# The first expert pair's rows from 0/1 products, and thirteen unread matmuls in the routing gap

**Trace summary.** How to read it: one execution, slowest core, us unless ns; L and a number is a source line. 1 busy time by engine, 2 the same in 40 slices (tenths; PEclk the granted TensorE clock), 3 DMA queues, 4 the chain that set the end, 5 groups by cost and what they waited for, 6 DMA issues and landing times.

```text
span 1504.4 us, 23232 instructions
## 1 busy us (share of the span) xinstructions
PE 1263.0 (84%) x8184; PEld 1113.6 (74%) x8184; DVE 1004.0 (67%) x1284; ACT 805.6 (54%) x875; POOL 172.9 (11%) x176
## 2 busy tenths in 40 slices
PE   6999999887199999999169999998853999999960
PEld 6999898787187777777169998988852877777750
DVE  3598534256288888887755984342662888888958
ACT  3544424133078888886326444241323888888851
POOL 5012322000600000000200122210002000000011
PEclk8999989798599999999579999997976999999985
DMA  9535321141679999997502223211416999999933
GB/s 267 194 113 154 102 88 57 60 168 42 216 285 389 388 386 399 387 387 295 183 24 63 74 83 101 88 57 60 168 56 229 375 391 388 392 389 388 400 125 137
DMA packets 124525, 321.52 MB, mean 214 GB/s; under 512 B 12058, under 2 KB 57824, under 8 KB 124320
## 3 DMA queue, kind: packets, MB, share of 16 engines
q1 hardware_dynamic: 102288, 248.02, 44.9%
q10 hardware_dynamic: 11728, 42.11, 7.6%
q0 software_dynamic: 10432, 30.36, 6.0%
HBM read 278.17 MB, written 42.31 MB: 213 GB/s over the span
## 4 chain that ended last, share of the span: by engine, by line
PE 51%; DVE 17%; issue 13%; ACT 9%; DVEq 4%; DMA 3%; ACTq 2%; POOL 1%; POOLq 0%; SPq 0%
PE ps L631 15%; PE ps L1058 9%; PE ps L897 7%; DVE ws L1960 5%; PE ps L1035 5%; PE ps L639 4%; ACT ws L1375 3%; DVE ws_more L1960 2%; PE ps L682 2%; DVEq L2086 1%; PE ps L1017 1%; PE ps L820 1%; DMA xd<-x,di 1%; POOL xd L563 1%; ACT L1446 1%
## 5 line engine op out<-in xcount | busy, mean ns | idle before, releaser
L631 PE MATMUL ps<-xsT,ws 128*128 128x260 f32 x2112 | 272.9, 293 | 7.6 <-DVE ws L1556 4.0
L631 PEld LDWEIGHTS ps<-xsT,ws 128*128 128x128 f32 x2112 | 268.3, 198 | 12.9 <-issue 7.3
L1035 PE MATMUL ps<-ws,XeT 128*128 128x512 f32 x1152 | 276.6, 396 | 0.7 <-DVE XeT L2096 0.7
L1035 PEld LDWEIGHTS ps<-ws,XeT 128*128 128x128 f32 x1152 | 215.7, 190 | 46.7 <-issue 1.1
L1960 DVE TENSOR_TENSOR ws<-raw,ws 128x1024 fp32r<-128x1024 f32 x128 | 152.4, 1221 | 14.6 <-ACT ws L1375 13.4
L1577 DVE TENSOR_TENSOR ws<-raw,ws 128x1024 fp32r<-128x1024 f32 x64 | 89.2, 1431 | 87.9 <-ACT ws L1121 86.4
L897 PE MATMUL ps<-ws,xsT 128*128 128x256 f32 (+1 forms) x960 | 128.6, 299 | 16.2 <-DVE xsT L1888 10.8
L1375 ACT ACTIVATE ws<-raw 128x1024 fp32r<-128x1024 f32 x128 | 129.7, 1056 | 22.2 <-PE ps L1058 15.6
L897 PEld LDWEIGHTS ps<-ws,xsT 128*128 128x128 f32 (+1 forms) x960 | 119.8, 186 | 23.4 <-issue 12.5
L1960 DVE TENSOR_TENSOR ws<-raw_a,ws 128x1024 fp32r<-128x1024 f32 x96 | 112.0, 1220 | 3.2 <-ACT ws L1375 3.1
L1375 ACT ACTIVATE ws<-raw_a 128x1024 fp32r<-128x1024 f32 x96 | 98.7, 1058 | 13.1 <-PE ps L1035 13.1
(11 more groups left out here) (365 smaller groups left out, 1818.5 us busy)
## 6 DMA issues: line engine op xcount, KB each, us to landing
raw<-in_exp_w_up SPq DMA_DIRECT2D x96, 512.0 KB, 8.4
raw<-in_exp_w_gate SPq DMA_DIRECT2D x64, 512.0 KB, 8.3
raw<-in_w_in SPq DMA_DIRECT2D x56, 512.0 KB, 5.7
raw_b<-in_exp_w_gate SPq DMA_DIRECT2D x48, 512.0 KB, 8.6
raw_a<-in_exp_w_down SPq DMA_DIRECT2D x48, 512.0 KB, 5.1
raw_b<-in_exp_w_down SPq DMA_DIRECT2D x48, 512.0 KB, 7.9
raw_a<-in_exp_w_up SPq DMA_DIRECT2D x32, 512.0 KB, 8.4
raw<-in_exp_w_down SPq DMA_DIRECT2D x32, 512.0 KB, 8.4
```

Source lines behind the costliest of these rows:

```text
L631: op = nc.tensor.matmul(ps[:, b + 2 * c + th, 0:HALF], w[a][:, k, c * P:(c + 1) * P], xsT[:, bb, 4 * half + k, th * HALF:(th + 1) * HALF], ...
L1035: op = nc.tensor.matmul(ps[:, 2 * e + m, :], XeT[:, bb, e, 2 * q + kk, :], w[a][:, kk, :], start=q + kk + i3 == 0, stop=q == 3 and kk == 1 ...
```

**Starting point.**

| | us |
|---|---|
| median of three runs | 1503.4 (1503.24 to 1504.12) |
| the profiled execution: its time, its span | 1506.27, 1504.4 |
| mean granted clock of TensorE | 0.904 of full |
| PE, DVE, ACT busy | 1263.0, 1004.0, 805.6 |

**Computes.**

```python
def _moe(x, router_w, router_b, wg, wu, wd):
    xt = x.reshape(Bn * T, D)
    logits = (xt @ router_w + router_b).astype(jnp.float32)
    probs = jax.nn.softmax(logits, axis=-1)
    pg = probs.reshape(-1, N_GROUPS, EXP_PER_GROUP)
    group_score = lax.top_k(pg, TOP_K)[0].sum(-1)
    g_sel = jnp.argmax(group_score, axis=-1)
    in_group = jnp.take_along_axis(pg, g_sel[:, None, None], axis=1)[:, 0]
    vals, idx = lax.top_k(in_group, TOP_K)
    gates = vals / vals.sum(-1, keepdims=True)
    ...
    h = jax.nn.silu(jnp.einsum('nd,edf->nef', xt, wg)) * jnp.einsum('nd,edf->nef', xt, wu)
    y = jnp.einsum('nef,efd->nd', h * combine[:, :, None].astype(h.dtype), wd)

# in _trunk, for each of the two layers
x = _layernorm(ALPHA * x + y_mix, ln1_g[l], ln1_b[l])
x = _layernorm(ALPHA * x + _moe(x, router_w, router_b, exp_w_gate[l], exp_w_up[l], exp_w_down[l]), ln2_g[l], ln2_b[l])
```

**Change tried.** For the first pair of each layer the rows no longer go through DRAM. VectorE writes a 0/1 matrix `chosen` (token by slot) for experts 0 and 1, into the space of Xe, and TensorE multiplies x by it in float32, which gives the transposed rows in PSUM directly. The scatter stays, for the other pairs; ScalarE's wait for it stands now ahead of the load of pair 1. TensorE also runs eleven matmuls of 512 columns after the logits and two after the slot counts, whose result nobody reads. Some semaphores are merged.

```diff
+    t["slot"] = np.broadcast_to(np.arange(SLOTS), (P, SLOTS))
...
+        chosen = Xe.rearrange("p e (t c) -> p e t c", c=SLOTS)[:, :, 0:TILES, :]
...
-                logits(4).then_inc(s["lg_ps"], 1)
-
+                logits(4).then_inc(s["routing_ps"], 1)
+
+                def keep_busy(times):
+
+                    for _ in range(times):
+                        nc.tensor.matmul(ps[:, 3, :], ident, table("dret"), start=True, stop=True, skip_group_check=True)
+
+                pe.wait_ge(pair_free[1], (l + 1) * PAIR_TURNS[1] + 1)
+                keep_busy(11)
...
-                pe.wait_ge(s["routed"], l + 1)
+                def first_pair():
+
+                    for e in range(2):
+                        wait_apart(pe, s["first_chosen"], l * 2 + e + 1)
+                        for k in range(KC):
+                            for t in range(TILES):
+                                r = rows_of(t)
+                                rows = x[0:r, t, :].rearrange("s (p k) -> s k p", k=KC)
+                                op = nc.tensor.matmul(ps[:, 2 * e + k // 4, (k % 4) * P:(k % 4) * P + SLOTS], rows[:, k, :],
+                                                      chosen[0:r, e, t, :], start=t == 0, stop=t == TILES - 1,
+                                                      skip_group_check=True)
+                        op.then_inc(s["xt_ps"], 1)
+                        pe.sem_inc(xe_loaded[e], 16)
+
                 for i in range(4):
                     pe.wait_ge(pair_free[i], (l + 1) * PAIR_TURNS[i] + 1)
+                keep_busy(2)
+                first_pair()
+                pe.wait_ge(s["routed"], l + 1)
                 most = pe.value_load(cnt_i[0:1, l:l + 1], min_val=0, max_val=TOK)
...
-                        n0 = pe.snap((before + rnd) * PAIRS)
-                        for e in range(2):
-                            turn_x(n0, e)
...
                             if not last:
                                 nxt, g1 = act.snap(n + 1), act.snap(g + 1)
+                                wait_apart(act, s["rows_out"], (l + 1) * (TILES * 32))
                                 for e in range(2):
                                     load_rows(g1, e)
...
-                        act.wait_ge(s["rows_out"], (l + 1) * (TILES * 32))
-                        for e in range(2):
-                            load_rows(0, e)
...
                 V.tensor_copy(posm[0:DEC_BATCH, 4, :], ps[0:DEC_BATCH, b, 64:80])
+                V.tensor_reduce(cnt[:, 0:1], ps[:, b, 80:96], AX.X, ALU.max)
+                TS(first_at[:], rt[:, 5, :, 0:2], float(PASSES * SLOTS), -float(PASSES * SLOTS), ALU.mult, ALU.add)
+                dve.drain()
+                free(dve, 0, 1)
+                TT(first_at[:], first_at[:], posm[:, :, 0:2], ALU.add)
+                dve.drain()
+
+                def choose():
+
+                    for e in range(2):
+                        TT(chosen[:, e], table("slot").unsqueeze(1).to_broadcast([P, TILES, SLOTS]),
+                           first_at[:, :, e:e + 1].to_broadcast([P, TILES, SLOTS]), ALU.is_equal).then_inc(s["first_chosen"], 1)
+                choose()
                 V.memset(keep_x[:], float(ALPHA))
```

More of the change, by code:

```diff
@@ L56 @@
               ("qdec", C_HEADS * P), ("kdec", C_HEADS), ("mean128", P), ("mean64", P), ("blockdiag", P),
-              ("before", P), ("ebase", N_EXPERTS), ("key4", 4), ("key16", 16), ("seqdelta", DEC_BATCH)]
+              ("before", P), ("ebase", N_EXPERTS), ("key4", 4), ("key16", 16), ("seqdelta", DEC_BATCH), ("slot", SLOTS)]
 TABLE_AT, _n = {}, 0
@@ L182, in build_program @@
         cnt = sb("cnt", [P, 8])
+        first_at = sb("first_at", [P, TILES, 2])
         cnt_i = sb("cnt_i", [P, DEPTH], i32)
@@ L286, in build_program @@
         ps = ctx.enter_context(nc.psum_tensor("ps", [P, 8, 512], f32))
-        SEMS = """waits_apart conv_loaded ident_loaded tables_loaded params_loaded zeroed params_ready small_in small_exp prob_exp lg_shifted x_tile_ready
+        SEMS = """waits_apart conv_loaded ident_loaded tables_loaded params_loaded zeroed params_ready exp_in exp_done x_tile_ready
           passes_known m_high m_low m_used w_high v_split e_used
@@ L293, in build_program @@
           k_sig q_silu v_b g_b k_ready clamped log_ab arg_ready e_ready qk_ready lev_ps lev_done
-          eb_ready p_ready tr_ps kT_sb ks_sb vx_ready kv_ps s_new ds_ps s_ready o_ps sq_sb ms_ps ms_root y_b y_a
+          eb_ready p_ready tr_ps kT_sb vx_ready kv_ps s_new ds_ps s_ready o_ps sq_sb ms_ps ms_root y_b y_a
           hg_out hg_in
-          rot_swapped rot_sin rot_k rot_q v_c g_c sc_ps sc_ready qd_ready cks_ps ctr_ps ckT_sb cks_sb cvx_ready ckv_ps cs_new
+          rot_swapped rot_sin rot_k rot_q v_c g_c sc_ps sc_ready cks_ps ctr_ps ckT_sb cks_sb cvx_ready ckv_ps cs_new
           cds_ps cs_ready co_ps co_sb cmean_ps cd_ready csq_sb cvar_ps cvar_root y_c cs_out cs_in
           y_high y_low mv_ready std_ready  ln_loaded w_out_ps ln1_done x1T_ps x1T_sb
-          lg_ps mask_ready pos_ps routed first_high first_low
-          blanked rows_out xt_ps xe_high xe_low silu_done h_done ht_ps ht_high ht_low
+          routing_ps mask_ready routed first_high first_low
+          blanked rows_out first_chosen xt_ps xe_high xe_low silu_done h_done ht_ps ht_high ht_low
           ye_sb out_rows got_scaled combined out_done
@@ L731, in _ @@
                 b = take(2, 1)
-                pe.wait_ge(s["ks_sb"], l + 1)
+                pe.wait_ge(s["kT_sb"], l + 1)
                 pe.wait_ge(s["vx_ready"], (l + 1) * 4)
@@ L827, in retained @@
                     pe.wait_ge(s["sc_ready"], l * 2 + j + 1)
-                    pe.wait_ge(s["qd_ready"], l * 2 + j + 1)
                     pe.wait_ge(s["cs_ready"], l * 2 + j + 1)
@@ L1000, in _ @@
                                               skip_group_check=True)
-                op.then_inc(s["pos_ps"], 1)
+                op.then_inc(s["routing_ps"], 1)
                 assert tuple(uses) == PAIR_TURNS, uses
                 assert unit[0] == MIX_UNITS
-                pe.wait_ge(s["routed"], l + 1)
+                def first_pair():
[10 more added lines that the diff above has]
+                        pe.sem_inc(xe_loaded[e], 16)
                 for i in range(4):
                     pe.wait_ge(pair_free[i], (l + 1) * PAIR_TURNS[i] + 1)
+                keep_busy(2)
+                first_pair()
+                pe.wait_ge(s["routed"], l + 1)
                 most = pe.value_load(cnt_i[0:1, l:l + 1], min_val=0, max_val=TOK)
@@ L1083, in _ @@
                         experts(PAIRS - 1, True)
+                        with pe.If(most > rnd * SLOTS + SLOTS):
+                            for e in range(2):
+                                turn_x(pe.snap((before + rnd + 1) * PAIRS), e)
         @block.scalar
@@ L1150, in _ @@
                 free(act, 0, 2)
-                act.wait_ge(s["small_in"], l + 1)
+                act.wait_ge(s["exp_in"], 2 * l + 1)
                 nc.scalar.activation(lamt[:, 0, :], lamt[:, 0, :], ACT.Exp)
@@ L1154, in _ @@
                 act.drain()
-                act.sem_inc(s["small_exp"], 1)
+                act.sem_inc(s["exp_done"], 1)
                 mixer_highs(3)
@@ L1269, in _ @@
                 act.drain()
-                act.sem_inc(s["ks_sb"], 1)
                 act.sem_inc(s["kT_sb"], 1)
@@ L1409, in _ @@
                 high(pair0, 2)
-                act.wait_ge(s["lg_shifted"], l + 1)
-                nc.scalar.activation(rt[:, 0], rt[:, 0], ACT.Exp).then_inc(s["prob_exp"], 1)
+                act.wait_ge(s["exp_in"], 2 * l + 2)
+                nc.scalar.activation(rt[:, 0], rt[:, 0], ACT.Exp).then_inc(s["exp_done"], 1)
                 highs(pair0, 3, 6)
@@ L1500, in _ @@
                             act.wait_ge(s["combined"], again + 1)
+                            r1 = nc.s_assert_within(act.snap(rnd + 1), 1, PASSES - 1,
+                                                    skip_runtime_bounds_check_because="the last pass has no other behind it")
+                            for e in range(2):
+                                act.dma_start(Xe[:, e, :], xd_v[e, r1]).then_inc(xe_loaded[e], 16)
                             highs(act.snap(again * PAIRS), 0, 6)
@@ L1605, in _ @@
                 dve.drain()
-                dve.sem_inc(s["small_in"], 1)
-                dve.wait_ge(s["small_exp"], l + 1)
+                dve.sem_inc(s["exp_in"], 1)
+                dve.wait_ge(s["exp_done"], 2 * l + 1)
                 TS(lamt[:, 1, :], lamt[:, 0, :], 2.0, None, ALU.add)
@@ L1813, in scores_done @@
                     dve.sem_inc(s["sc_ready"], 1)
-                    dve.sem_inc(s["qd_ready"], 1)
                 def states_done(j, first):
@@ L1964, in _ @@
                 lows(pair0, 0, 2)
-                dve.wait_ge(s["lg_ps"], l + 1)
+                dve.wait_ge(s["routing_ps"], 2 * l + 1)
                 TT(lg[:, 0:4, :], ps[:, 4, 0:64].rearrange("p (t e) -> p t e", t=4),
```

(14 more changed lines are left out.)

**Forecast.** It took the idle gap between routing and first gate matmul as the bound, an earlier start shifting everything after. Gains of 12.8 and 1.9 us (layer 0) and 11.0 (layer 1), about 25, less 2, gave 1480 us, range 1474 to 1490.

**Effect.** The edit cost 2.7% of the run time.

The changed kernel took 1544.43 us (median of 4 runs, 1543.27 to 1545.03), the kernel before 1503.32 us beside it (4 runs, 1502.49 to 1504.12). The ratio is 1.0268, with a 95% interval of 1.0251 to 1.0286: 41 us slower. The profiled execution of the changed kernel has a span of 1543.2 us, against 1504.4; the one of the kernel before was 3 us above its median, so the two spans differ by 38.8 us and not by 41.

What follows compares the result with a forecast made beforehand.

Steps and rivals of the forecast that it cites:

- the price of the 80 float32 products: Before the first gate matmul, each layer: 0.22 us per 128-column product, 17.8 us at full clock, 35.6 at 0.50.
- The wait that goes: Between routing and first gate matmul: scatter and Xe load leave the path; scatter ends near 407.5, hidden before pair 1 (413).
- The eleven unread matmuls: After the logits, layer 0: start at 368.1 us, bring the clock back, end at 379.2, just ahead of the mask (379.7).
- Its premise: Clock came back about 3.5 us into the steady work of either layer's first expert, so likewise after two unread matmuls.
- The two that follow the slot counts: Two unread matmuls before the products: cover VectorE's making of the matrix, ready at about 382.8 us in layer 0.
- VectorE's two operations: Making of the 0/1 matrix before the products: two more operations, estimated at 0.8 us each.
- The price of the spacing: New products in each layer: no separate term; all priced at 0.22 us from other float32 products.
- The price of the 8-row tile: New products in each layer: no separate term; all 80 priced alike at 0.22 us.
- The clock: TensorE in the gap: unread matmuls decide, since the products cost 17.8 us at full clock but 35.6 at 0.50.
- its rival at half clock: Unread matmuls don't restore the clock: they last 18.9 us, products 35.6, about 13 us later per layer, near 1530; chance 0.07.
- The sum: Whole kernel: layer 0 gains 12.8 plus 1.9 us, layer 1 11.0; about 25, less 2, giving 1480 us.
- the 0.7 us for TensorE's register load: Between products and first gate matmul: 0.7 us added, putting layer 0's first gate matmul at 401.3.

**Why the prediction was wrong.**

The step that failed is the price of the 80 float32 products of a layer, put at 0.22 us each, 17.8 us in all. They took 47.3 us in each layer, and that is the main cause of the measured outcome. The price was taken from float32 products elsewhere in the kernel whose stationary operand lies in neighbouring columns; there one instruction follows the next after 110 to 112 ns. In the new products the stationary operand is every eighth column of x, 32 bytes apart, and one instruction follows the next after 234 to 241 ns. With nothing changed but that spacing (neighbouring columns in its place) the products took 24.0 us a layer and the kernel 1493.2 us instead of 1544.4; the kernel before takes 1502 to 1503. So the spacing alone decides between a loss of 41 us and a gain of 9.

Point by point:

- **The wait that goes.** The prediction said that the scatter and the reload leave the path of the first pair, and that the later scatter stays hidden. Both held: the products follow the unread matmuls at once, and the transposes of pair 1 begin without idle time before them, at 463.7 us. That is also so where the products were quickest (neighbouring columns, 128-row tiles throughout) and pair 1 was due at 426.4.
- **The eleven unread matmuls.** Forecast to end at 379.2 us, just ahead of the expert mask; they ended at 379.8 and the clock was 1.00, from 371.7 on, 3.2 us after the first of them began. That step held. Its premise, that in the kernel before the clock comes back about 3.5 us into the steady work of the first expert, was read loosely: it came back 3.9 us after the first gate matmul began in layer 0, but in layer 1 at 1155.2, 1.1 us ahead of the first gate matmul and 3.4 after the first transpose. The two that follow the slot counts were to be hidden behind VectorE's making of the matrix. In layer 0 they ran at a clock of 0.50 (from 382.0 to 385.4 us) and took 3.7, so the products began at 385.5 instead of 382.8: a miss of 2.7 us, 0.5 of which comes from logits that were over later. In layer 1 they took 2.0 and the products began 15.3 us after the last logits, as forecast. VectorE's two operations took 0.78 us each, where 0.8 had been estimated.
- **The price of the spacing.** Missed, and the largest part of the failed step. With 128-row tiles throughout, the 160 instructions of a layer took 38.1 us with spaced and 18.0 with neighbouring columns, both at a clock of 1.00: 20.1 us a layer for the spacing alone, 237 against 111 ns an instruction.
- **The price of the 8-row tile.** Missed too. The fifth tile of x has only the 8 sample rows, and the sum counted its products like the others. Each turn between a 128-row and an 8-row operand costs time: four distances of 200 to 214 ns in a group of ten whose others are 111 to 112. With neighbouring columns the products took 24.0 us with the 8-row tile and 18.0 when every tile had 128 rows.
- **The clock.** The prediction saw the clock as the thing that decides, and its rival at half clock was 35.6 us of products and 1530 us. The clock did fall, 3.3 us after the products began in layer 0 and 4.1 after in layer 1, though TensorE had been brought to full clock and stayed busy. But it is the smaller part: ten instructions take 2.76 us at 1.00 and up to 2.99 at 0.50, so the 16 such groups of a layer lose at most 4 us, and 2 us more go in each gate stretch that starts slow (7.5 and 7.9 us for 24 matmuls instead of 5.7). With the unread matmuls taken out altogether the kernel took 1544.8 us, the same. So the chance of 0.07 for slower came true for another reason than the one it was given for: the unread matmuls did bring the clock back, and the products were slow at either clock. The fall is itself a consequence: with neighbouring columns (mean clock of the kernel 0.931 to 0.935 in eight executions, against 0.904 to 0.906 in four of the changed kernel) or with full rows (one execution, 0.934) it did not happen; only spacing and turns together brought it.
- **The sum.** With neighbouring columns and 128-row tiles throughout, the products took 18.0 us and the kernel 1477.7, where the prediction had said 17.8 and 1480. The first gate matmul came at 397.1 us instead of 401.3, but in that execution the last logits were over 4.2 us earlier, at 363.9; from there to the first gate matmul it was 33.2 us, as forecast, and 33.5 in layer 1 against 33.8. Part of this is luck. The products began 15.4 us after the logits in layer 0, where 14.7 had been forecast, and the 0.7 us for TensorE's register load, which no run shows, didn't come: in both layers the gate matmuls follow the last product without idle time.

The three effects don't simply add. Taking away the spacing saves 23.3 us a layer, taking away the turns 9.2, both 29.3. The sum of the two is 3.2 us too large, because the fall of the clock needs both and is counted in each. At full clock throughout, 16 groups of 2.76 us would take 44.2 us (an estimate), 3.1 less than measured; against that the spacing is worth 20.2 us a layer, the turns 6.1 and both 26.2, which adds up.

Two pages of the Trainium skill bear on it. The Trainium skill, "TensorE: Matmul & The Clock Gate", section "LDWEIGHTS (loading the stationary operand)", gives the time of a load as its columns divided by 1.2 per ns, which makes an estimate of 107 ns for 128. The distance of 110 to 112 ns between instructions with neighbouring columns at full clock is near it, the 237 ns with spaced ones is not. The load records themselves, which overlap the products, are longer: 192 ns with neighbouring columns and 335 with spaced ones. The Trainium skill, "SBUF — State Buffer", section "Door 1: The DMA port swizzle", says that SBUF has lines of 16 bytes, that each access that crosses to a new line pays, and that float32 can be stepped for free only up to four elements. By that rule a spacing of eight float32 is dear, and the products agree, at 237 against 111 ns.

The transposes of Xe don't agree with it. Their stationary operand is spaced by the same 32 bytes, and in the kernel before, in the midst of the expert loop, they are as quick as any. (That it is the stationary one is read from the transposes of x for the logits, whose call has the same form: for the 8-row tile their loads have 8 rows and 128 columns, the first row below.) The timeline of the kernel before, the loads of that tile and then eight transposes of Xe:

```profile
366.16 0.92 PEld L959 LDWEIGHTS ps<-tab,x 8*128 8x128 f32 x8
...
633.09 1.09 PEld L1017 LDWEIGHTS ps<-tab,Xe 128*128 128x128 f32 x8
...
633.32 1.04 PE L1017 MATMUL ps<-tab,Xe 128*128 128x128 f32 x8
```

The transposes of Xe come 108 to 111 ns apart, at a clock of 1.00. So what is shown is that spacing doubles the distance in float32 products, which take two instructions each, and not in transposes, which take one. Why the two forms differ was not settled. It is also why the trap was easy to miss: the same access pattern stands in the kernel before, at no cost.

**What to carry to other kernels.**

A matmul's price is taken from a row with the same stationary access pattern and the same form, not only the same shape and type: here the spacing of the stationary columns cost a factor of 2.1, and a transpose with the same spacing gave no warning. The run with neighbouring columns is a measurement and not yet a remedy: the rows of the first pair come out in another order of the width, and the expert weights would have to be in that order too, which was not tried. The tile of 8 rows mixed into a stream of full ones cost about 0.4 us in each group of ten instructions at full clock, 6.0 us a layer; with 128 rows read in its place the cost was gone. Whether grouping the products of the small tile together helps was not tried. Unread matmuls that hold the clock are worth what the clock is worth to the work behind them: nothing where the spaced operand sets the pace (1544.8 us without them, 1544.4 with them), 41 us with neighbouring columns and the 8-row tile (1534.2, 1493.2), and 9.5 us with neighbouring columns and full rows (1487.3, 1477.7), where the products bring the clock back by themselves.

**What the runs showed of the hardware that was not expected.**

- The distance between float32 product instructions with spaced stationary columns hardly follows the granted clock: 235 to 240 ns at 1.00 and 234 to 241 at 0.50. With neighbouring columns it does follow it: 111 to 112 ns at 1.00, and 213 at 0.50 where the unread matmuls were taken out. So do the transposes of Xe, though their columns are spaced: in the kernel before they were 213 ns apart at 0.50, ahead of the first pair, and 108 to 111 at 1.00, within the expert loop.
- The clock can fall under a TensorE that the trace shows as 100% busy: with spaced columns and turns to the 8-row tile it went from 1.00 to 0.50 after 3.3 us of products in layer 0 and 4.1 in layer 1, and came back only during the gate matmuls.
- A stream may be able to hold a clock that it can't raise. Products with neighbouring columns and turns to the 8-row tile ran 24.0 us at 1.00 when they began there, and 43.7 us at 0.50 when they began there; without the turns the same stream brought the clock back about 5 us after its start, in both layers.
